# Hybrid attention and DeltaNet layer on eight cores: normalised transposes made one superblock ahead, convolution groups split per pair of heads

## The chip, the cores and the metric

One Trainium2 chip, all eight cores, one launch. Each core runs the same program on its own quarter of one of the two sequences and shares nothing with the others. The time is that of the slowest core in device microseconds (us). The engines are named as in the profile: PE (TensorE matmul), PEld (its weight load), DVE (VectorE), ACT (ScalarE), POOL (GpSimd), SP (which issues the DMAs). Each engine takes its instructions in the order in which the program has them and waits on semaphores for the others.

## The reference

For x of 2 x 8192 x 1024 the layer is

```python
u   = rms_norm(h)
p   = u @ w_in                       # attn q,k,v | delta q,k,v | out-gate | decay, beta
A   = chunked_rel_attention(...)     # own chunk of 64 and the 8 before
dq, dk, dv = silu(causal_conv4(dqkv)) per channel; q, k L2-normalised
B   = gated_delta_rule(dq, dk, dv, g, beta)    # chunked, S carried along the sequence
h   = h + concat[rms_norm(A), rms_norm(B) * silu(gate)] @ w_out
h   = h + relu(rms_norm(h) @ w_ff1)**2 @ w_ff2
```

The delta rule carries a state S of 128 x 128 per head along the whole sequence: `v_new = T^-1 (beta v - ...)`, `S = S * decay + k_tail^T v_new`, where T is a unit lower triangular matrix of one block.

## The kernel before

**Tiling.** A sequence has 8192 tokens and four cores; each core owns 2048 tokens. Because S has to be carried from the start, a core also runs all 6144 positions ahead of its own (zeros where there are none). Work goes by superblocks of 256 tokens (`SBT`): `npre` = 24 ahead of the own ones and `nown` = 8 own, each of two blocks of 128 tokens (`TT` = 2).

**Stages.** The first 22 superblocks make up the deep phase (`deep` true in the loop of L389): only the state is needed, so only keys and values of the delta rule are worked. The other 10 make up the second phase, with attention and queries. Then comes the MLP (L907 on). Between them all engines meet in a barrier and weights are loaded.

**What one superblock needs in the deep phase.**

- `S1` (L495): load x, normalise it into `ub` (bf16), transpose it with 16 PE transposes through the one PSUM tile `psT` into `uT` (eight slices of 128 x 256; a slice is copied out by DVE or ACT in turn before the next two transposes may use `psT`). Then it spawns `S1grp` for keys (group 1) and values (group 2) and `S1ab` (decay and beta).
- `S1grp` (L517) goes through its four heads one after the other. For a head: eight projection matmuls into one of the two PSUM banks of `next_pp`, an ACT copy into `prw`, four DVE instructions for the convolution into `cv`, three ACT instructions and a DVE product for SiLU into `cs`; for keys also the square on POOL (`sq`), a matmul with ones, two ACT instructions and a DVE product into `dkT`; for values a POOL copy into `dvT`. After the four heads come eight transposes through `psT` and one ACT copy into `Ktm` or `Vtm`.
- `S2` (L594), one per block: decays (`dsm`, `Gb`, `Lm`), the matrix `At` (four DVE instructions), and its inverse by six doubling levels. At a level PE makes the next `At` (copied by ACT) and `Bt` (copied by DVE), then the product into `XB` (added by DVE). Then POOL makes `Vb` and `Kd`.
- `S3a` (L673), one per block: the state: `Rr` on DVE, product with `XB`, `Vn` on ACT, product with `Kd`, `Sst` on DVE, `Sbf` on ACT.

**What sets the order.** All of these are Python generators; a `yield` ends a hop. `run_round` (L858) keeps a list of live generators with a time each, takes the one with the least time, lets it emit one hop, and gives it the finish time that a table of durations in `Prog.op` yields. The hops' order of emission is the order of every engine's instructions. In the deep phase round R (L884) runs `S34pair(R-1)`, the two `S2` of superblock R and `S1(R+1)`. A round here means one pass of that loop: from a round's first product of `Rr` and `XB` on PE to the next round's.

**Lines of the profile.** Most instructions are recorded in helpers: `mm` is L251, `tr` (transposes) L255, `act` L261 and L264, `tten` L271, `ts` L275, `stt` L282, `cp` on DVE and POOL L289. So rows are told apart by tile names.

Of the kernel before, what the change touches and what calls it, by code (L numbers as in the profile page):

```python
# [14 lines left out]
SBT = 256  # L15
# [188 lines left out]
def build_program(npre, nown, debug=None):  # L204
# [18 lines left out]
    with root:  # L223
# [165 lines left out]
        for ph, (sb_lo, sb_hi, deep) in enumerate(phases):  # L389
          with ExitStack() as s1:  # L390
# [3 lines left out]
            NS2 = 2 if deep else 1  # L394
            if deep:
# [99 lines left out]
            def S1(sb):  # L495
                A = sb % NA
                att = sb >= npre - 2
# [8 lines left out]
                for kt in range(8):  # L506
                    for tt in range(TT):
                        tr(psT[:, tt * 128:(tt + 1) * 128], ub[tt][:, kt * 128:(kt + 1) * 128], ident_bf[:])
                    cp("act" if kt % 2 else "dve", uT[A][:, kt, :], psT[:, 0:SBT])
# [7 lines left out]
            def S1grp(sb, grp):  # L517
                A = sb % NA
                pw, cv_, cs_, sq_, sd_ = prw[grp], cv[grp], cs[grp], sq[grp], cv[grp]
                for h in range(4):  # L520
# [3 lines left out]
                    for kt in range(8):  # L524
                        mm(pp[:, 0:SBT], Wc(kt, c0, c0 + 128), uT[A][:, kt, :], start=(kt == 0), stop=(kt == 7))
# [19 lines left out]
                if grp > 0:  # L545
                    srcT, dst = (dkT[A], Ktm[A]) if grp == 1 else (dvT, Vtm[A])
                    for h in range(4):
                        for tt in range(TT):
                            tr(psT[:, (h * TT + tt) * 128:(h * TT + tt + 1) * 128], srcT[h][:, tt * 128:(tt + 1) * 128], ident_bf[:])
                    cp("act", dst[:].rearrange("p h t d -> p (h t d)"), psT[:, 0:4 * TT * 128])  # L550
                    yield

            def S1ab(sb):
                A = sb % NA
                att = sb >= npre - 2
                for tt in range(TT):
# [14 lines left out]
                if att:  # L571
                    slot = sb % NR
                    kr, sq_, sd_ = kraw[0], sq[3], sd2[3]
                    for p_ in range(4):
                        pp = next_pp()
                        c0 = 512 + 128 * p_
                        for kt in range(8):
                            mm(pp[:, 0:SBT], Wc(kt, c0, c0 + 128), uT[A][:, kt, :], start=(kt == 0), stop=(kt == 7))
# [94 lines left out]
            def S3a(blk):  # L673
# [48 lines left out]
                for kt in range(8):  # L722
                    mm(pg[:, 0:512], uT[A][:, kt, tsl], Win[:, kt, 3072:3584], start=(kt == 0), stop=(kt == 7))
# [6 lines left out]
            def S4att(blk):  # L730
# [151 lines left out]
            run_round([(S1(sb_lo), 1)])  # L882
            if deep:
                for R in range(sb_lo, sb_hi + 1):  # L884
# [8 lines left out]
            else:  # L893
                for r_ in range(sb_lo * TT, sb_hi * TT + 1):
# [153 lines left out]
```

How the kernel before makes its waits and increments, by code:

```python
                    def body(e):  # L187
                        for o in self.ops[eng]:
                            for t in o["waits"]:
                                s, v = resolve(t)
                                e.wait_ge(sems[s], v)
                            if o["fn"] is not None:
                                ins = o["fn"](e)
                                if o["inc"] is not None:
                                    ins.then_inc(sems[o["inc"][0]], o["inc"][1])
```

## Time and profile before

| | us |
|---|---|
| median of 3 runs (5144.63 to 5278.28) | 5154.27 |
| the profiled execution, its own time | 5154.27 |
| its span on the slowest core | 5152.7 |
| around the span | 1.6 |
| spans of the eight cores | 5133.7 to 5152.7 |

The profile is of core 5. Busy time is given per engine; "idle before" is the time in which an engine stood still ahead of an instruction, with what ended that time. The granted clock is a share of 2.4 GHz and has two levels in the rows, 0.50 and 1.00; a value between is a mean over a stretch. The deep phase lies between about 66 and 2235 us of the span, the second phase and its weight loads between there and about 4400, the MLP behind it. Both 320.22 and 2177.80 are starts of a round; 19 rounds lie between them, and at 2177.80 begins the round that runs the last `S2` pair and no `S1`.

### The profile page before, as it was taken

How to read it: one execution, taken by the hardware profiler on the slowest of the kernel's cores; microseconds unless marked ns; L12 is line 12 of the kernel's file. 1: busy time of each engine (PE TensorE's matmuls, PEld its weight loads, DVE VectorE, ACT ScalarE, POOL GpSimd, SP SyncE). 2: the span in 40 equal slices, each digit the busy share in tenths (PEclk: the TensorE clock that was granted, in tenths of full speed). 3: DMA queues.
4: the chain of work that ended last, by engine and by line, in shares of the span. 5: the costliest groups of instructions: out<-in, count | busy, mean ns of one | idle time of the engine just before them, and what ended most of it. 6: DMA issues, size and time to landing. Idle time of an engine off the chain costs nothing.

```text
span 5152.7 us, 70102 instructions; the slowest of 8 cores (5133.7 to 5152.7 us)
## 1 busy us (share of the span) xinstructions
PE 3061.5 (59%) x21974; PEld 2520.4 (49%) x21974; DVE 2001.7 (39%) x4664; ACT 1757.9 (34%) x4182; POOL 668.1 (13%) x1406
## 2 busy tenths in 40 slices
PE   1666666666666666634555645555555555067878
PEld 1666666666566566533444434344444444044545
DVE  2455555555555545523444343434444443100000
ACT  2333433333433333323333333333333332222221
POOL 0111111111111111101110110101001010022322
PEclk9777777777777777766777777777777777578889
DMA  2000000000000000040000000000000000610000
GB/s 65 17 9 9 17 9 9 17 9 9 17 9 9 17 9 9 5 152 28 9 9 9 16 10 25 9 17 9 17 25 9 17 9 17 233 57 33 17 33 25
DMA packets 32509, 133.47 MB, mean 26 GB/s; under 512 B 5776, under 2 KB 5776, under 8 KB 29072
## 3 DMA queue, kind: packets, MB, share of 16 engines
q1 hardware_dynamic: 32144, 128.99, 7.4%
q8 instruction: 182, 2.98, 0.2%
q14 instruction: 183, 1.50, 0.1%
HBM read 112.18 MB, written 16.78 MB: 25 GB/s over the span
## 4 chain that ended last, share of the span: by engine, by line
PE 38%; DVE 22%; ACT 17%; issue 13%; DMA 6%; POOL 2%; DVEq 1%; ACTq 1%; SPq 0%; POOLq 0%
PE ps L251 36%; DVE cv L282 8%; ACT cs L261 6%; DVE cv L275 2%; PE psT L255 2%; DMA fstg<-w_ff 2%; ACT PTa L261 2%; ACT cv L261 2%; DVE Sst L282 2%; DMA stg<-w_in 1%; DVE Lm L282 1%; DVEq L191 1%; ACT gsm L261 1%; DMA xt<-xs 1%; DVE At L282 1%
## 5 line engine op out<-in xcount | busy, mean ns | idle before, releaser
L251 PE MATMUL ps<-XB,At 128*128 128x128 f32 x3072 | 486.1, 309 | 131.9 <-ACT At L261 85.2
L251 PE MATMUL ps<-At,Bt 128*128 128x128 f32 x3072 | 514.2, 322 | 19.8 <-ACT Bt L261 19.1
L251 PEld LDWEIGHTS ps<-XB,At 128*128 128x128 f32 x3072 | 432.6, 218 | 162.8 <-issue 158.9
L251 PE MATMUL ps<-uT,Win 128*128 128x256 bf16 (+1 forms) x3168 | 449.8, 302 | 101.6 <-DVE ab L289 75.9
L251 PEld LDWEIGHTS ps<-At,Bt 128*128 128x128 f32 x3072 | 469.9, 234 | 27.9 <-issue 24.6
L282 DVE SCALAR_TENSOR_TENSOR cv<-prw,smallt,cv 128x256 f32<-128x256 f32 x876 | 438.2, 500 | 93.2 <-DVE cv L282 1.8
L251 PEld LDWEIGHTS ps<-uT,Win 128*128 128x128 bf16 x3168 | 324.7, 111 | 183.3 <-issue 114.7
L289 DVE COPY Bt<-ps 128x512 f32<-128x512 f32 x320 | 220.1, 688 | 474.8 <-PE ps L251 460.2
L251 PE MATMUL ps<-Bt,At 128*128 128x128 f32 x2560 | 396.7, 306 | 1.9 <-DVE XB L271 0.9
L261 ACT ACTIVATE cs<-cv 128x256 f32<-128x256 f32 x292 | 121.5, 416 | 776.7 <-DVE cv L282 772.4
L251 PEld LDWEIGHTS ps<-Bt,At 128*128 128x128 f32 x2560 | 370.1, 222 | 4.2 <-issue 4.0
L261 ACT ACTIVATE At<-ps 128x512 f32<-128x512 f32 x384 | 226.6, 590 | 387.1 <-PE ps L251 387.0
L271 DVE TENSOR_TENSOR XB<-ps,XB 128x512 f32<-128x512 f32 x384 | 263.7, 687 | 242.4 <-PE ps L251 241.8
L271 DVE TENSOR_TENSOR cs<-cv,cs 128x256 f32<-128x256 f32 x292 | 124.2, 425 | 498.9 <-ACT cs L261 494.8
L251 PE MATMUL ps<-sq,ones_bf 128*128 128x256 bf16 x164 | 54.3, 349 | 369.0 <-POOL sq L271 276.1
L255 PE MATMUL psT<-ident_bf,ub 128*128 128x128 bf16 x512 | 101.7, 286 | 283.6 <-DVE uT L289 183.9
L261 ACT ACTIVATE cs<-cs 128x256 f32<-128x256 f32 x584 | 243.1, 416 | 55.1 <-ACT cs L261 2.2
L251 PE MATMUL ps<-vaug,PTa 128*128 128x65 bf16 x640 | 50.0, 204 | 354.0 <-ACT PTa L261 354.0
L527 POOL COPY prw<-halo 128x3 f32<-128x3 f32 x292 | 57.4, 197 | 1477.9 <-ACT prw L261 1468.1
L251 PE MATMUL ps<-nT,W 128*128 128x256 bf16 x2048 | 245.1, 286 | 5.2 <-ACT nT L261 5.2
L251 PE MATMUL ps<-W,aT 128*128 128x512 bf16 x1024 | 222.3, 379 | 12.5 <-POOL aT L271 12.5
L271 POOL TENSOR_TENSOR aT<-rz 128x256 bf16<-128x256 f32 x256 | 156.7, 612 | 561.4 <-ACT rz L261 556.3
(169 smaller groups left out, 4859.1 us busy)
## 6 DMA issues: line engine op xcount, KB each, us to landing
xt<-xs SPq DMA_DIRECT2D x64, 512.0 KB, 3.6
fstg<-w_ff SPq DMA_DIRECT2D x32, 1024.0 KB, 5.8
stg<-w_in SPq DMA_DIRECT2D x8, 1796.0 KB, 8.8
xres<-xs SPq DMA_DIRECT2D x16, 512.0 KB, 3.7
out<-xres SPq DMA_DIRECT2D x16, 512.0 KB, 2.8
hh<-out SPq DMA_DIRECT2D x16, 512.0 KB, 5.2
out<-obuf SPq DMA_DIRECT2D x16, 512.0 KB, 2.9
stg<-w_in SPq DMA_DIRECT2D x8, 768.0 KB, 4.3
```

What stands on the lines that cost most here:

```text
L191: e.wait_ge(sems[s], v)
L251: P.op("pe", lambda e: e.matmul(out, lhsT=lhsT, rhs=rhs, start=start, stop=stop, skip_group_check=skip), r=[lhsT, rhs], w=[out], dur=d_)
L255: P.op("pe", lambda e: e.transpose(out=out, in_=in_, identity=ident), r=[in_, ident], w=[out], dur=0.3 if in_.dtype == F32 else 0.16)
L261: P.op("act", lambda e: e.activation(out=out, in_=in_, func=func, bias=bias, scale=scale), r=[in_, bias, scale], w=[out], dur=d_)
L271: P.op(eng, lambda e: e.tensor_tensor(out=out, in0=in0, in1=in1, op=op), r=[in0, in1], w=[out], dur=edur(eng, out))
L275: P.op(eng, lambda e: e.tensor_scalar(out=out, in0=in0, scalar1=s1, scalar2=None, op0=op0), r=[in0, s1], w=[out], dur=edur(eng, out))
L282: P.op("dve", lambda e: e.scalar_tensor_tensor(out=out, in0=in0, scalar=scalar, in1=in1, op0=op0, op1=op1), r=[in0, scalar, in1], w=[out], ...
L289: P.op(eng, lambda e: e.tensor_copy(out=out, in_=in_), r=[in_], w=[out], dur=edur(eng, out))
L527: P.op("pool", lambda e, pw=pw, ft=ft: e.tensor_copy(out=pw[:, 0:3], in_=halo[:, ft, :]), r=[(halo, ft)], w=[pw])
```

## The change

`S1` is cut in two for the deep phase. `S1pre` loads, normalises and transposes into `uT`; it is now run for superblock R+2 in round R, beside `S1spawn(R+1)`, which starts the groups of superblock R+1 on the `uT` made a round earlier. `uT` has four buffers instead of three. The groups of keys and values are each split into two of two heads, with buffers `prw`, `cv`, `cs`, `sq` of their own; a group now transposes its own two heads and copies 512 columns out. The second phase keeps its groups and its order. Nothing is computed otherwise.

```diff
+            NU = NA + 1 if deep else NA
+            NG = 6 if deep else 3
...
-                groups = [S1grp(sb, 1), S1grp(sb, 2), S1ab(sb)]
-                if sb >= npre - 1:
-                    groups.insert(0, S1grp(sb, 0))
-                yield ("spawn", groups)
...
+            def S1groups(sb):
+                if deep:
+                    gl = [S1grp(sb, 1, 0, 2, 0), S1grp(sb, 1, 2, 4, 1), S1grp(sb, 2, 0, 2, 2), S1grp(sb, 2, 2, 4, 3), S1ab(sb)]
...
+            def S1spawn(sb):
+                yield ("spawn", S1groups(sb))
+
+            def S1grp(sb, grp, h_lo, h_hi, gid):
...
+                U = sb % NU
+                pw, cv_, cs_, sq_, sd_ = prw[gid], cv[gid], cs[gid], sq[gid], cv[gid]
+                for h in range(h_lo, h_hi):
...
-                    cp("act", dst[:].rearrange("p h t d -> p (h t d)"), psT[:, 0:4 * TT * 128])
+                    cp("act", dst[:, h_lo:h_hi, :, :].rearrange("p h t d -> p (h t d)"), psT[:, 0:nh * TT * 128])
...
-                        gens.append((S1(R + 1), 1))
+                        gens.append((S1spawn(R + 1), 1))
+                    if R + 2 < sb_hi:
+                        gens.append((S1pre(R + 2), 1))
```

What this does to the engines' queues is seen in a round in the middle of the deep phase. The names carry their numbers here: cv1 and cs1 belong to a key chain and cv2 and cs2 to a value chain before; after, chains 0 and 1 are keys and 2 and 3 are values. First DVE before, around the second pair of heads; XB and Bt belong to the doubling levels.

```order
L271 TENSOR_TENSOR XB0_0<-ps6,XB0_0 128x512
L271 TENSOR_TENSOR dkT1_0_0<-cs1_0,cv1_0 128x256
L271 TENSOR_TENSOR XB1_0<-ps2,XB1_0 128x512
L289 COPY Bt0_1_0<-ps5 128x512
L275 TENSOR_SCALAR cv2_0<-prw2_0,smallt 128x256
L282 SCALAR_TENSOR_TENSOR cv2_0<-prw2_0,smallt,cv2_0 128x256 x3
L271 TENSOR_TENSOR cs2_0<-cv2_0,cs2_0 128x256
L289 COPY Bt1_1_0<-ps2 128x512
L271 TENSOR_TENSOR XB0_0<-ps3,XB0_0 128x512
L275 TENSOR_SCALAR cv1_0<-prw1_0,smallt 128x256
L282 SCALAR_TENSOR_TENSOR cv1_0<-prw1_0,smallt,cv1_0 128x256 x3
L271 TENSOR_TENSOR cs1_0<-cv1_0,cs1_0 128x256
```

Now the same engine after: the last two of the first four heads, which follow two more of the same kind, and what stands behind them.

```order
L275 TENSOR_SCALAR cv2_0<-prw2_0,smallt 128x256
L282 SCALAR_TENSOR_TENSOR cv2_0<-prw2_0,smallt,cv2_0 128x256 x3
L271 TENSOR_TENSOR cs2_0<-cv2_0,cs2_0 128x256
L275 TENSOR_SCALAR cv3_0<-prw3_0,smallt 128x256
L282 SCALAR_TENSOR_TENSOR cv3_0<-prw3_0,smallt,cv3_0 128x256 x3
L271 TENSOR_TENSOR cs3_0<-cv3_0,cs3_0 128x256
L289 COPY ab1_0<-ps0 128x8
L271 TENSOR_TENSOR gsm0_1_0<-ab1_0,smallt 128x4
L271 TENSOR_TENSOR gsm0_1_0<-gsm0_1_0,smallt 128x4
L275 TENSOR_SCALAR gsm0_1_0<-gsm0_1_0 128x4
L282 SCALAR_TENSOR_TENSOR Sst<-Sst,dsm0_0,ps4 128x128 x4
L282 SCALAR_TENSOR_TENSOR Lm0_0<-ps3,dsm2_0,maskP 128x128 x4
```

Before, heads and doubling levels take turns on DVE. After, all eight heads stand ahead of the doubling levels in two runs of four: four ahead of the first `Sst` and `Lm`, four behind `At`. From the first `Bt` copy of level 2 to the last `XB` of level 6 no row of `S1` is left on DVE.

The second place is PE at doubling level 1, after the change. Block 0's first products stand ahead of the last four transposes of `ub`, block 1's behind them.

```order
L251 MATMUL ps1<-sq0_0,ones_bf 128x256
L251 MATMUL ps3<-At0_0_0,Bt0_0_0 128x128 x4
L251 MATMUL ps5<-Bt0_0_0,At0_0_0 128x128 x4
L255 MATMUL psT<-ident_bf,ub0_0 128x128
L255 MATMUL psT<-ident_bf,ub1_0 128x128
L255 MATMUL psT<-ident_bf,ub0_0 128x128
L255 MATMUL psT<-ident_bf,ub1_0 128x128
L251 MATMUL ps6<-At1_0_0,Bt1_0_0 128x128 x4
L251 MATMUL ps2<-Bt1_0_0,At1_0_0 128x128 x4
L255 MATMUL psT<-ident_bf,dvT0_0 128x128 x2
L255 MATMUL psT<-ident_bf,dvT1_0 128x128 x2
```

And the DVE rows that these wait for: the copy of the slice of `uT` between the two `Bt`.

```order
L271 TENSOR_TENSOR cs3_0<-cv3_0,cs3_0 128x256
L282 SCALAR_TENSOR_TENSOR Sst<-Sst,dsm3_0,ps4 128x128 x4
L271 TENSOR_TENSOR dkT2_1_0<-cs0_0,cv0_0 128x256
L289 COPY Bt0_1_0<-ps5 128x512
L289 COPY uT2_0<-psT 128x256
L289 COPY Bt1_1_0<-ps2 128x512
L271 TENSOR_TENSOR dkT2_3_0<-cs1_0,cv1_0 128x256
L271 TENSOR_TENSOR XB0_0<-ps3,XB0_0 128x512
```

Before, the `ub` transposes stand at the same place of level 1, but no convolution is ahead of the copies that free `psT`. After, those copies have `cs3`, `Sst` and `dkT` ahead of them.

## Rows read from the trace of the kernel before

**Rows 1.** Page, parts 1 and 2: busy time; PE and its granted clock in 40 slices.

```profile
PE 3061.5 (59%) x21974; PEld 2520.4 (49%) x21974; DVE 2001.7 (39%) x4664; ACT 1757.9 (34%) x4182; POOL 668.1 (13%) x1406
...
PE   1666666666666666634555645555555555067878
...
PEclk9777777777777777766777777777777777578889
```

**Rows 2.** Stretches of the deep phase; the first row names the columns.

```profile
core 5: us, PE busy (x) PEld busy (x) DVE busy (x) ACT busy (x) POOL busy (x), PEclk, DMA share, GB/s
320.22:2177.80 1857.58, 1251.50 (x8740) 1150.63 (x8741) 942.10 (x2262) 702.25 (x1726) 254.06 (x570) 0.77 0.04 11
1197.74:1296.56 98.82, 67.23 (x461) 61.97 (x461) 49.60 (x120) 36.95 (x91) 13.22 (x30) 0.76 0.04 11
1394.17:1487.73 93.56, 63.11 (x460) 57.92 (x461) 49.80 (x120) 37.01 (x92) 13.49 (x30) 0.79 0.04 12
2177.80:2228.15 50.35, 42.13 (x336) 41.05 (x337) 27.70 (x61) 12.86 (x26) 6.57 (x7) 0.86 0.00 1
2178.00:2182.00 4.00, 4.00 (x20) 4.00 (x21) 1.37 (x6) 1.20 (x5) 0.00 (x0) 0.50 0.00 0
2196.00:2226.00 30.00, 29.81 (x267) 29.46 (x265) 14.83 (x22) 7.44 (x13) 5.30 (x6) 1.00 0.01 1
```

**Rows 3.** DVE groups between 320.22 and 2177.80: busy us, mean ns | idle before.

```profile
L289 DVE COPY Bt<-ps 128x512 f32<-128x512 f32 x190 | 130.5, 687 | 220.3 <-PE ps L251 210.7 <-PE psT L255 9.6
L271 DVE TENSOR_TENSOR cs<-cv,cs 128x256 f32<-128x256 f32 x152 | 64.7, 425 | 257.6 <-ACT cs L261 253.5 <-ACT At L261 2.1 <-ACT prw L261 2.0
L271 DVE TENSOR_TENSOR dkT<-cs,cv 128x256 bf16<-128x256 f32 x76 | 36.0, 473 | 81.2 <-ACT cv L261 81.2
L289 DVE COPY uT<-psT 128x256 bf16<-128x256 bf16 x76 | 21.4, 282 | 0.5 <-issue 0.3
L275 DVE TENSOR_SCALAR ub<-xt,nss 128x1024 bf16<-128x1024 f32 x19 | 14.2, 747 | 0.0
```

**Rows 4.** Timeline of the round without S1, 2177.80 to 2228.15, DVE and PE.

```profile
2177.80 2.04 PE L251 MATMUL ps<-Rr,XB 128*128 128x128 f32 x8 [0.36 <-DVE dsm L289]
...
2183.03 1.70 DVE L282 SCALAR_TENSOR_TENSOR Sst<-Sst,dsm,ps 128x128 f32<-128x128 f32 x4 [0.64 <-PE ps L251]
...
2189.51 3.32 DVE L282 SCALAR_TENSOR_TENSOR At<-ps,gsm,Lm 128x128 f32<-128x128 f32 x8
...
2199.55 0.69 DVE L271 TENSOR_TENSOR XB<-ps,XB 128x512 f32<-128x512 f32 x1 [0.20 <-PE ps L251]
...
2224.80 0.69 DVE L271 TENSOR_TENSOR XB<-ps,XB 128x512 f32<-128x512 f32 x1 [2.15 <-PE ps L251]
...
2228.15 1.13 PE L251 MATMUL ps<-Rr,XB 128*128 128x128 f32 x8 [2.34 <-DVE Rr L282]
```

**Rows 5.** Timeline, first superblock alone: one head (93 us), one decay chain (78 us).

```profile
78.75 0.17 DVE L289 COPY ab<-ps 128x8 f32<-128x8 f32 x1 [5.01 <-PE ps L251]
...
81.04 0.17 DVE L275 TENSOR_SCALAR gsm<-gsm 128x4 f32<-128x4 f32 x1 [1.00 <-ACT gsm L261]
...
93.44 0.35 DVE L275 TENSOR_SCALAR cv<-prw,smallt 128x256 f32<-128x256 f32 x1 [0.17 <-POOL prw L527]
93.90 1.66 DVE L282 SCALAR_TENSOR_TENSOR cv<-prw,smallt,cv 128x256 f32<-128x256 f32 x3
...
97.24 0.42 DVE L271 TENSOR_TENSOR cs<-cv,cs 128x256 f32<-128x256 f32 x1 [1.68 <-ACT cs L261]
97.58 0.35 DVE L275 TENSOR_SCALAR cv<-prw,smallt 128x256 f32<-128x256 f32 x1
```

**Rows 6.** Timeline, end of an S1: a key norm with nothing ahead of it on DVE.

```profile
1194.16 0.60 DVE L271 TENSOR_TENSOR dkT<-cs,cv 128x256 bf16<-128x256 f32 x1 [1.83 <-ACT cv L261]
```

**Rows 7.** Waits between 320.22 and 2177.80: us in total, times, longest.

```profile
PE psT L255 <- DVE uT L289: 84.3, 76, 1.6
```

More of the change, by code:

```diff
@@ L508, in S1 @@
                         tr(psT[:, tt * 128:(tt + 1) * 128], ub[tt][:, kt * 128:(kt + 1) * 128], ident_bf[:])
-                    cp("act" if kt % 2 else "dve", uT[A][:, kt, :], psT[:, 0:SBT])
+                    cp("act" if kt % 2 else "dve", uT[U][:, kt, :], psT[:, 0:SBT])
                     if kt % 2:
                         yield
-                groups = [S1grp(sb, 1), S1grp(sb, 2), S1ab(sb)]
-                if sb >= npre - 1:
-                    groups.insert(0, S1grp(sb, 0))
-                yield ("spawn", groups)
-            def S1grp(sb, grp):
+            def S1groups(sb):
+                if deep:
+                    gl = [S1grp(sb, 1, 0, 2, 0), S1grp(sb, 1, 2, 4, 1), S1grp(sb, 2, 0, 2, 2), S1grp(sb, 2, 2, 4, 3), S1ab(sb)]
+                else:
+                    gl = [S1grp(sb, 1, 0, 4, 1), S1grp(sb, 2, 0, 4, 2), S1ab(sb)]
+                    if sb >= npre - 1:
+                        gl.insert(0, S1grp(sb, 0, 0, 4, 0))
+                return gl
+            def S1(sb):
+                yield from S1pre(sb)
+                yield ("spawn", S1groups(sb))
+            def S1spawn(sb):
+                yield ("spawn", S1groups(sb))
+            def S1grp(sb, grp, h_lo, h_hi, gid):
                 A = sb % NA
-                pw, cv_, cs_, sq_, sd_ = prw[grp], cv[grp], cs[grp], sq[grp], cv[grp]
-                for h in range(4):
+                U = sb % NU
+                pw, cv_, cs_, sq_, sd_ = prw[gid], cv[gid], cs[gid], sq[gid], cv[gid]
+                for h in range(h_lo, h_hi):
                     ft = 4 * grp + h
@@ L546, in S1grp @@
                     srcT, dst = (dkT[A], Ktm[A]) if grp == 1 else (dvT, Vtm[A])
-                    for h in range(4):
+                    nh = h_hi - h_lo
+                    for h in range(h_lo, h_hi):
                         for tt in range(TT):
-                            tr(psT[:, (h * TT + tt) * 128:(h * TT + tt + 1) * 128], srcT[h][:, tt * 128:(tt + 1) * 128], ident_bf[:])
-                    cp("act", dst[:].rearrange("p h t d -> p (h t d)"), psT[:, 0:4 * TT * 128])
+                            o_ = ((h - h_lo) * TT + tt) * 128
+                            tr(psT[:, o_:o_ + 128], srcT[h][:, tt * 128:(tt + 1) * 128], ident_bf[:])
+                    cp("act", dst[:, h_lo:h_hi, :, :].rearrange("p h t d -> p (h t d)"), psT[:, 0:nh * TT * 128])
                     yield
@@ L722, in S3a @@
                 for kt in range(8):
-                    mm(pg[:, 0:512], uT[A][:, kt, tsl], Win[:, kt, 3072:3584], start=(kt == 0), stop=(kt == 7))
+                    mm(pg[:, 0:512], uT[sb % NU][:, kt, tsl], Win[:, kt, 3072:3584], start=(kt == 0), stop=(kt == 7))
                 silu_(sg[:], pg[:, 0:512], sg[:])
```

36 lines of the change are left out of this document (20 added, 16 removed).

## The prediction

> **What bounds the kernel now.** I read the page first [rows 1]. No engine is full: PE 59%, DVE 39%, ACT 34%. The slices show three parts, and the change touches only the first, the deep phase, whose PE line reads 6 in most slices. So nothing can be concluded from a sum of busy times; the deep phase is a chain, and the chain has to be found.
>
> Next I cut the deep phase into rounds [rows 2]. Between 320.22 and 2177.80 lie 19 rounds in 1857.58 us, so 97.8 us each. Most look like 1197.74 to 1296.56 (98.8 us), a few like 1394.17 to 1487.73 (93.6 us). The shorter one has the same number of matmuls and almost the same DVE time, but a granted clock of 0.79 instead of 0.76. The last round, from 2177.80, runs S2 and S3a without any S1 and takes 50.35 us. So S1 adds 97.8 - 50.35 = 47.4 us to a round. That is the number the change has to lower.
>
> Third, the groups on DVE [rows 3]. Two idle times stand out. One is 257.6 us over 152 SiLU products (cs), 1.7 us each, ended by ACT: DVE sends the convolution off, the next instruction in its queue needs three ACT instructions on it, and nothing behind may pass. The other is 220.3 us over 190 Bt copies, 11.6 us a round, ended by PE: the doubling levels make DVE wait for matmuls. In the kernel before, heads and levels take turns in the queue, so a part of these level waits is spent on convolutions.
>
> **The change part by part.** I work it out on DVE, as the round without S1 plus what S1 puts into the DVE queue at its new places. After the change the whole of S1 stands outside levels 2 to 6, so its rows simply add, except where I say otherwise.
>
> The base is 50.35 us [rows 2]. Its parts matter later: At is complete at 2189.51 + 3.32 = 2192.83, the first XB sum of level 1 starts at 2199.55, that of level 6 at 2224.80 [rows 4]. So levels 2 to 6 cost 25.25 us, with PE busy 29.81 of 30.00 us at clock 1.00 [rows 2]. Nothing of S1 fits in there for PE, but DVE has 14.83 us of work in those 30: a convolution would fit, and the change leaves none there.
>
> 1. Heads. From one convolution to the next in the first superblock, where S1 runs alone, it is 97.58 - 93.44 = 4.14 us, 1.68 of it the wait for ACT [rows 5]. Eight heads: 33.1 us. Splitting the groups makes four independent chains, but the queue still holds each SiLU product right behind its convolution, so no other chain fills the 1.68 us.
> 2. Decay chains. From the copy of ab to the last instruction 81.04 + 0.17 - 78.75 = 2.46 us, twice: 4.9 us [rows 5].
> 3. Key norms. dkT waits on average 81.2 / 76 = 1.07 us for ACT [rows 3], and 1.83 us where nothing else stood ahead of it in DVE's queue [rows 6]. Now the first two come together, then the other two after Sst, all with an empty DVE queue; I take 1.8 us of wait and 0.47 of work each, four times: 9.1 us. By the mean of the row it would be 6.2.
> 4. uT copies 4 x 0.28 = 1.1 us and ub 0.75 us [rows 3]: 1.9 us. They were in the round before too. That they belong to a later superblock takes nothing off the queue. The load of x, on SP's queue, keeps its two issues per round.
> 5. Sst of the second block is 1.70 us [rows 4]. In the base it lies under level 1; now it stands behind the eighth head: 1.7 us.
> 6. Level 1. In the base it takes 2199.55 - 2192.83 = 6.7 us from At. Block 0's share now runs beside the second four heads. Block 1's waits behind the last transposes of ub, which need psT, which a DVE copy behind the eighth head, Sst and dkT frees. Then come two products, four matmuls each of a 1.1 to 2.0 us form [rows 4], the Bt copies of 0.69 us twice, and the wait for the first product with XB: about 2 x 1.8 + 1.4 + 1.5 = 6.5 us. Replaced 6.7, added 6.5: -0.2.
> 7. The wait ahead of Sst in the base, 0.64 us [rows 4], and as much again that DVE waits there for ACT's decays by my estimate, vanish under the first four heads: -1.3.
> 8. Behind level 1 stand two pairs of key transposes and level 2 may begin at the low clock: 0.4 us if not, 3 to 4.5 us if PE is at half speed through both (priced in rival 1); I take 0.8, near the end that the base shows.
>
> Sum: 50.35 + 33.1 + 4.9 + 9.1 + 1.9 + 1.7 - 0.2 - 1.3 + 0.8 = 100.4. Walking the same rows with every wait between DVE and ACT, I find another 1.5 us in small gaps (ACT busy with the squares and ub while the second head waits, two projections on PE ahead of Rr). I take 102 us a round against 97.8. Bounds: 97.5 if dkT waits only 1.07 us and those gaps close; 106 with PE at half clock wherever it sits on the chain.
>
> The ACT copies into Ktm and Vtm become four of 512 columns instead of two of 1024. They lie beside the doubling matmuls, where ACT is busy for 7.44 of 30 us [rows 2], and I cost them at nothing; without that cover a round would grow by what two more instructions cost to start, well under 1 us. The larger buffers cost no time.
>
> How often: 21 rounds carry an S1. 21 x (102 - 97.8) = 88 us. The prologue runs the same eight heads in two runs of four and the next superblock's ub beside them: between -8 us (four chains for the waits of two) and +3; I take -3. The second phase and the MLP keep their order. The profiled execution took 5154.27 us, which is also the median shown: 5154 + 88 - 3 = 5239, say 5240 us.
>
> **Where the skill speaks.** The same eight matmuls of Rr and XB take 2.04 us at 2177.80 and 1.13 us at 2228.15 [rows 4]; the clock is 0.50 in the 4 us behind the first and 1.00 in the 30 us ahead of the second [rows 2]. The Trainium skill, "TensorE: Matmul & The Clock Gate", section "Part 1: The HAM clock gate", says that half rate is the default and activity releases it, and that idle time brings it back. It speaks against this change: the first four heads leave PE with almost nothing for some 15 us. By the rule each stretch behind such a hole starts slow, which is rival 1; the trace agrees in kind. If the clock stayed up, the two products of step 6 would cost 2 x 0.9 us less, and the round would be nearer 100.
>
> **Rivals.**
>
> 1. Cold PE. The holes under the two runs of heads put PE at half clock beyond what step 6 has. Price: eight matmuls take 2.04 - 1.13 = 0.91 us more [rows 4], and on the chain there are five such groups more (a projection ahead of Rr, two of transposes of At, two first products with XB): 4.5 us less the 0.8 of step 8, so 105.7 a round: 21 x 7.9 - 3 = +163, 5317 us. For it: the clock of 0.50 at 2178 to 2182. Against: from 2196 on it is 1.00 without a break [rows 2].
> 2. A wash. The key norms wait as long as before (9.1 - 6.2 = 2.9 us less than I took), for which the mean of the row speaks [rows 3]; against it, before the change other rows of DVE are worked during that wait. 102 - 2.9 = 99.1 a round, 21 x 1.3 - 3 = +24, 5178 us.
> 3. Faster. One mechanism: the chain from the eighth head to level 1 is not there, because block 1's first products are not held by psT. The 84.3 us of PE waiting for uT copies over 19 rounds, 76 times and never over 1.6 us [rows 7], speak for a short hold. If also dkT finds its ACT result ready, the round loses 9.1 - 1.9 = 7.2 us and 2.3 us of the 6.5 of level 1, because a part of it slips under the heads: 102 - 9.5 = 92.5, 21 x (-5.3) - 3 = -114, 5040 us. It decides from the point where more than 4.2 us of my additions are absent. Against it: the longest wait of 1.6 was measured with no convolution ahead of the copy, and the DVE queue now has one.
>
> **How the numbers follow.** My forecast, 100.5 to 103.5 a round, is 5208 to 5271 us: 0.35. Rival 1: 0.26. Rival 2: 0.24. Rival 3: 0.15. A difference of 2% (103 us) is about what a measurement of this kernel can tell from none. Over 5257 lie rival 1 and about a third of the forecast: 0.38. Rival 3 passes -2% in two of three cases: 0.10. The rest, 0.52, is within 2%. The range leaves out what lies below 5110, which is most of rival 3, and what lies above 5325, a third of rival 1; the forecast and rivals 1 and 2, which share its sign, have 5165 to 5320 by themselves.
>
> **What would show it.** Right: rounds of about 102 us; eight heads in two runs of about 16.5 us on DVE with PE almost idle in the first; levels 2 to 6 in about 25 us at clock 1.00; idle time ahead of cs still 1.7 us each; PE waiting for a uT copy for over 5 us once or twice a round instead of four times about 1.1 us. Wrong: rounds below 97.8 us, dkT waits under 1 us, or heads less than 4 us apart on DVE; if the heads keep 4.14 us and the round is still short, then the base and S1 overlap somewhere I took as a sum.

## The result and the profile after

The changed kernel takes 5338.59 us in the median of 12 runs (5269.22 to 5382.3), the kernel before, run beside it, 5155.23 us (5144.63 to 5278.28). The ratio is 1.026, with an interval of 1.0214 to 1.0299: slower, by more than 2%, to which I had given a chance of 0.38. In some executions the cores of one die run at a lower clock and take longer, so the ratios leave out executions in which this makes over 1%, and in the profiled execution I read core 5, on the die that ran at the higher clock. The span of core 5 grew from 5152.7 to 5257.6 us.

The page of core 5, parts 1 and 2: busy time of the engines, then PE and its granted clock in 40 slices.

```profile
PE 2872.0 (55%) x21974; PEld 2347.0 (45%) x21974; DVE 2056.4 (39%) x4664; ACT 1784.1 (34%) x4226; POOL 685.6 (13%) x1406
...
PE   1455645655564565461555555465554556158778
...
PEclk8777767777777777775777778777787777579889
```

Against [rows 1] DVE's busy time grew by 55 us, half of what the core lost, and PE's busy time even fell by 189.5 us with as many matmuls. So the busy times alone do not tell where the time went, and the rounds have to be read.

Stretches of core 5 (the first row names the columns): 19 rounds together; one round; in it, from the first head to the second key norm; the first products of level 1; levels 2 to 6.

```profile
core 5: us, PE busy (x) PEld busy (x) DVE busy (x) ACT busy (x) POOL busy (x), PEclk, DMA share, GB/s
236.10:2189.11 1953.01, 1078.08 (x8746) 991.55 (x8744) 992.52 (x2260) 725.25 (x1763) 270.68 (x570) 0.75 0.04 11
1164.96:1267.18 102.22, 56.78 (x467) 52.38 (x463) 52.30 (x119) 38.25 (x93) 14.29 (x31) 0.75 0.04 11
1169.67:1198.91 29.24, 3.25 (x18) 2.22 (x19) 14.66 (x40) 12.80 (x33) 1.62 (x3) 0.52 0.06 18
...
1217.10:1220.80 3.70, 3.70 (x19) 3.61 (x18) 1.84 (x4) 1.25 (x3) 0.61 (x1) 0.50 0.02 7
1237.00:1262.00 25.00, 25.00 (x224) 24.81 (x222) 12.15 (x18) 7.39 (x12) 0.00 (x0) 1.00 0.01 1
```

19 rounds take 1953.01 us, 102.8 each, where [rows 2] have 97.8. From the first head to the second key norm PE has 3.25 us of work in 29.24. The deep phase ends with a barrier matmul, at 2344.2 us against 2239.7: +104.5. From there to the barrier at the end of the second phase it is +4.4, and behind that -4.0. Nearly the whole loss of this core lies in the deep phase.

One round of the deep phase on DVE, and the transposes of `ub` on PE, from the timeline (start, duration, engine, line, operation; in brackets the idle time ahead and what ended it).

```profile
1169.67 0.35 DVE L275 TENSOR_SCALAR cv<-prw,smallt 128x256 f32<-128x256 f32 x1
1170.13 1.66 DVE L282 SCALAR_TENSOR_TENSOR cv<-prw,smallt,cv 128x256 f32<-128x256 f32 x3
1173.47 0.43 DVE L271 TENSOR_TENSOR cs<-cv,cs 128x256 f32<-128x256 f32 x1 [1.68 <-ACT cs L261]
...
1186.69 0.16 DVE L289 COPY ab<-ps 128x8 f32<-128x8 f32 x1
...
1196.40 0.37 PE L255 MATMUL psT<-ident_bf,ub 128*128 128x128 bf16 x2 [19.75 <-DVE uT L289]
...
1204.30 0.34 DVE L275 TENSOR_SCALAR cv<-prw,smallt 128x256 f32<-128x256 f32 x1
...
1212.73 1.40 DVE L275 TENSOR_SCALAR cv<-prw,smallt 128x256 f32<-128x256 f32 x1
1214.23 2.86 DVE L282 SCALAR_TENSOR_TENSOR cv<-prw,smallt,cv 128x256 f32<-128x256 f32 x3
...
1223.45 1.69 DVE L282 SCALAR_TENSOR_TENSOR Sst<-Sst,dsm,ps 128x128 f32<-128x128 f32 x4
...
1228.28 0.37 PE L255 MATMUL psT<-ident_bf,ub 128*128 128x128 bf16 x2 [7.24 <-DVE uT L289]
...
1236.21 0.69 DVE L271 TENSOR_TENSOR XB<-ps,XB 128x512 f32<-128x512 f32 x1 [1.61 <-PE ps L251]
...
1261.61 0.69 DVE L271 TENSOR_TENSOR XB<-ps,XB 128x512 f32<-128x512 f32 x1 [2.17 <-PE ps L251]
```

The eight heads stand in two runs, 1169.67 to 1186.69 and 1204.30 to 1223.45. Each SiLU product still waits some 1.7 us for ACT. PE's two longest waits for a copy of `uT`, 19.75 and 7.24 us, end with copies that stand behind heads. Levels 2 to 6 have DVE to themselves, 25.4 us.

The waits of these 19 rounds (us in total, times, longest), the rows that answer to [rows 3, 7]:

```profile
PE psT L255 <- DVE uT L289: 643.8, 76, 20.4
...
DVE cs L271 <- ACT cs L261: 263.0, 152, 2.2
...
DVE Bt L289 <- PE ps L251: 246.2, 171, 4.1
...
DVE dkT L271 <- ACT cv L261: 118.2, 76, 1.9
DVE XB L271 <- PE ps L251: 113.7, 195, 2.8
...
DVE Rr L282 <- PE ps L251: 12.1, 19, 0.7
```

The last two of these in the kernel before, between 320.22 and 2177.80:

```profile
DVE XB L271 <- PE ps L251: 52.0, 72, 1.7
...
DVE Rr L282 <- PE ps L251: 20.4, 19, 1.1
```

The wait for ACT ahead of `cs` is what it was. Those for `Bt`, `dkT` and `XB` grew. PE's wait for `uT` grew from 84.3 to 643.8 us.

### The profile page after: what moved, and what is told of

The parts are those of the page before. It is cut to its first block, busy times and chain, and to the rows that moved or that the text cites. A ratio compares the mean times of both kernels' runs of the same rounds, so it can differ in the third digit from the quotient of the medians.

```text
span 5329.0 us, 70266 instructions; the slowest of 8 cores (5257.6 to 5329.0 us)
## 1 busy us (share of the span) xinstructions
PE 2940.4 (55%) x21974; PEld 2384.7 (45%) x21974; DVE 2055.6 (39%) x4664; ACT 1784.8 (33%) x4226; POOL 686.1 (13%) x1406
## 4 chain that ended last, share of the span: by engine, by line
PE 42%; DVE 21%; ACT 17%; issue 12%; DMA 5%; DVEq 1%; ACTq 1%; POOL 0%; SPq 0%; POOLq 0%
PE ps L251 40%; DVE cv L282 8%; ACT cs L261 6%; PE psT L255 2%; DVE cv L275 2%; DMA fstg<-w_ff 2%; ACT PTa L261 2%; DVE Lm L282 2%; DVE Sst L282 2%; DMA stg<-w_in 1%; ACT cv L261 1%; DVE At L282 1%; ACT gsm L261 1%; DVEq L191 1%; DVE Rr L282 1%
## 5 line engine op out<-in xcount | busy, mean ns | idle before, releaser
L282 DVE SCALAR_TENSOR_TENSOR cv<-prw,smallt,cv 128x256 f32<-128x256 f32 x876 | 472.0, 539 | 96.7 <-DVE cv L282 4.6
L251 PE MATMUL ps<-uT,Win 128*128 128x256 bf16 (+1 forms) x3168 | 480.8, 320 | 35.9 <-ACT cv L261 16.6
L251 PE MATMUL ps<-At,Bt 128*128 128x128 f32 x3072 | 478.1, 307 | 20.7 <-ACT Bt L261 20.4
L255 PEld LDWEIGHTS psT<-ident_bf,ub 128*128 128x128 bf16 x512 | 45.7, 110 | 919.3 <-issue 914.9
L251 PEld LDWEIGHTS ps<-At,Bt 128*128 128x128 f32 x3072 | 434.1, 219 | 27.7 <-issue 25.9
L251 PE MATMUL ps<-XB,At 128*128 128x128 f32 x3072 | 418.1, 289 | 6.5 <-ACT At L261 4.8
L251 PEld LDWEIGHTS ps<-uT,Win 128*128 128x128 bf16 x3168 | 342.9, 117 | 132.4 <-issue 46.6
L251 PEld LDWEIGHTS ps<-XB,At 128*128 128x128 f32 x3072 | 387.1, 202 | 12.3 <-issue 10.5
L251 PE MATMUL ps<-W,aT 128*128 128x512 bf16 x1024 | 246.2, 408 | 11.7 <-POOL aT L271 11.7
L251 PEld LDWEIGHTS ps<-nT,W 128*128 128x128 bf16 x2048 | 217.9, 107 | 48.5 <-issue 7.0
```

What stands on the lines that cost most here:

```text
L251: P.op("pe", lambda e: e.matmul(out, lhsT=lhsT, rhs=rhs, start=start, stop=stop, skip_group_check=skip), r=[lhsT, rhs], w=[out], dur=d_)
L255: P.op("pe", lambda e: e.transpose(out=out, in_=in_, identity=ident), r=[in_, ident], w=[out], dur=0.3 if in_.dtype == F32 else 0.16)
L282: P.op("dve", lambda e: e.scalar_tensor_tensor(out=out, in0=in0, scalar=scalar, in1=in1, op0=op0, op1=op1), r=[in0, scalar, in1], w=[out], ...
```

## The experiments

Three theories stood at the start. A: DVE's queue is the chain, and the loss comes because the heads no longer lie between the doubling levels, where DVE waits for PE anyway. B: the early transposes are to blame by themselves, because they hold `psT` and so PE. C: PE's half clock, or waits that no order can fill. All rounds below are means over 19 rounds between two starts of a first product of `Rr` and `XB`, on one core (core 5 in before, after, e8, e10, e13 and e14, core 1 in e1, e2, e4b, e5b and e7, core 2 in e9, 3 in e6, 0 in e15). DVE's busy and idle time of a round come from the same stretch.

| kernel | stretch, us | round | DVE busy | DVE idle | median, us | ratio to before (95%) |
|---|---|---|---|---|---|---|
| before | 223.1 to 2080.7 | 97.8 | 49.6 | 48.1 | 5155.23 | |
| after | 236.1 to 2189.1 | 102.8 | 52.2 | 50.6 | 5338.59 | 1.026 (1.021 to 1.030) |
| e1_split | 228.0 to 2109.0 | 99.0 | 50.0 | 49.0 | 5206.82 | 1.006 (1.002 to 1.010) |
| e2_prefetch | 228.2 to 2170.7 | 102.2 | 49.5 | 52.7 | 5283.17 | 1.018 (1.010 to 1.027) |
| e13_heads_back | 224.6 to 2054.8 | 96.3 | 49.6 | 46.7 | 5154.70 | 0.997 (0.993 to 1.001) |
| e6_ut_act | 232.8 to 2180.3 | 102.5 | 50.8 | 51.7 | 5274.91 | 1.020 (1.017 to 1.023) |
| e9_key_hop | 240.0 to 2141.5 | 100.1 | 50.0 | 50.1 | 5226.98 | 1.013 (1.008 to 1.017) |
| e10_warm | 236.3 to 2250.9 | 106.0 | 52.2 | 53.8 | 5337.48 | 1.035 (1.033 to 1.038) |
| e5b_before_hop | 222.5 to 1991.5 | 93.1 | 49.7 | 43.4 | 5104.25 | 0.984 (0.977 to 0.991) |
| e4b_after_hop | 209.5 to 1869.9 | 87.4 | 49.8 | 37.6 | 4945.86 | 0.955 (0.948 to 0.962) |
| e7_split_hop | 199.5 to 1884.6 | 88.7 | 48.6 | 40.1 | 4986.28 | 0.965 (0.960 to 0.971) |
| e8_prefetch_hop | 218.7 to 1814.3 | 84.0 | 48.2 | 35.8 | 4867.95 | 0.941 (0.938 to 0.945) |
| e14_best | 206.8 to 1926.3 | 90.5 | 50.4 | 40.1 | 4934.10 | 0.958 (0.956 to 0.959) |
| e15_hop_both | 212.8 to 1802.0 | 83.6 | 48.2 | 35.5 | 4824.98 | 0.933 (0.927 to 0.939) |

DVE's work is nearly the same in all of them, 48 to 52 us. What differs most is how long it stands still, 35.5 to 53.8 us. The changed kernel itself is an exception: of its 5.0 us a round over before, 2.6 are busy time, and the last section says what makes most of them. For the readings below, here is the order of one round on DVE in ten of these kernels, one letter for a run of equal instructions (`C` convolution of a head, `s` its SiLU product, `k` key norm, `u` copy into `uT`, `b` the cast into `ub`, `S` state, `L` `Lm`, `R` `Rr`, `A` `At`, `B` and `X` the `Bt` copies and `XB` sums of the levels, `a g` decay chain, `G d` the decays of `S2`).

```
before  RdGdGbddddSLRuAAuSuBuBXagggXBCsCsagggBXkXBCsBXCsXBkCsBXBCsBXkCsXCsXk
e13     RdGdGbddddSLRuAAuSuBuBXagggXBCsCsagggBXkXBCsBXCsXBkCsBXBCsBXkCsXCsXk
e1      RdGdGbddddSLRuAAuSuBuBXagggXBCsCsCsCsagggBXkkXBCsBXCsCsCsXBkkBXBX
e2      RdGdGbagggddddCsCsagggSLkuRAAuCsCsuSkBuBXCsCsBkXCsBCsXkBXBX
after   RdGdGbagggddddCsCsCsCsagggSLkukRAAuCsCsuCsCsSkBuBkXBXBXBXBX
e9      RdGdGbagggddddCsCsCsCsagggSLuRAAukukCsuCsSBCsCsuXBkkXBXBXBX
e5b     RdGdGbddddSLRuAAuSuBuBXagggXBCCagggBXsXBkBXCBCBsXsBXkCXBsXCXskCXsCsk
e7      RdGdGbddddSLRuAAuSuBuBXagggXBCCCCagggBXsXBkkBXCCBCCBsXsBXkkXBX
e4b     RdGdGbagggddddCCCCagggSLsusRAkAkuCCSBCBCusXsXsBkBkXBXBXBX
e8      RdGdGbagggddddCCagggSLsusRAkAuCuSBsCBuXsXBkCBXBsXCXBBsCXkBBsXCBskX
```

**The change in two halves.** First the split alone, then the early transposes alone.

```diff
-            NU = NA + 1 if deep else NA
+            NU = NA
...
-                        gens.append((S1spawn(R + 1), 1))
-                    if R + 2 < sb_hi:
-                        gens.append((S1pre(R + 2), 1))
+                        gens.append((S1(R + 1), 1))
```

> Groups split per pair of heads, but S1pre stays in the round of its groups (three uT). Theory A (the loss comes from heads that no longer lie between the doubling levels, wherever that comes from): the two runs of four heads now start at level 2 and level 3, so they fill a part of the level waits, but levels 4 to 6 stay empty: 98 to 101 us a round, 5155 to 5220 us. Theory B (the loss comes from the early transposes, which hold psT in the middle of the round): gone here, so not slower than before, 5100 to 5155 us.

```diff
-            NG = 6 if deep else 3
+            NG = 3
...
-                if deep:
-                    gl = [S1grp(sb, 1, 0, 2, 0), S1grp(sb, 1, 2, 4, 1), S1grp(sb, 2, 0, 2, 2), S1grp(sb, 2, 2, 4, 3), S1ab(sb)]
-                else:
-                    gl = [S1grp(sb, 1, 0, 4, 1), S1grp(sb, 2, 0, 4, 2), S1ab(sb)]
...
+                gl = [S1grp(sb, 1, 0, 4, 1), S1grp(sb, 2, 0, 4, 2), S1ab(sb)]
```

> Transposes made one superblock earlier, but groups of four heads as before. Theory A: two heads come ahead of the first Sst, two behind At, and four between levels 1 and 4, which fill level waits: 96 to 99 us a round, 5110 to 5180 us. Theory B (the early transposes hold psT): PE waits for uT copies as after the change, 101 to 103 us a round, 5220 to 5265 us.

The split alone takes 99.0 us a round and 5207 us, as A had it; the early transposes alone take 102.2 a round, both together 102.8. So nearly all of the loss is in the early transposes, at the value that I had written beside theory B. My expectation under A was at fault: I had thought that four-head groups would keep their place between the levels, but the order shows that half of the heads stand ahead of the second `S` in e2. The other half does stand between the levels, and still e2 loses 4.4 of the 5.0 us: the loss does not go by the number of heads that left the levels, and what each place costs is not worked out here. A and B had not been told apart.

**The heads put back.** In e2, the groups of a round are given a later start in the planner's time.

```diff
-                live = [[now, i, g] for i, (g, w) in enumerate(gens)]
+                late = max(P.efree.values())
+                live = [[now if w == 1 else late + w, i, g] for i, (g, w) in enumerate(gens)]
...
-                        gens.append((S1spawn(R + 1), 1))
+                        gens.append((S1spawn(R + 1), 30))
```

> Early transposes with groups of four heads (the run that cost 4.6 us a round), but the planner may start the heads of a round only 30 us of its own time after the round's start. That puts every instruction of a full round on DVE and on PE back into the order of the kernel before; what stays of the change is that the transposes serve the superblock after next. Theory A (the place of the heads in the queues is the whole cost): rounds of 97 to 98.5 us as before, time 5140 to 5175. Theory B (the early transposes cost by themselves): rounds of 100 to 103, time 5210 to 5280.

96.3 us a round, and no measurable difference to before. The transposes are still made a round early; the queues of a full round are in the order of before, and with that the loss is gone. The waits of e2, and then of e13, for `uT`:

```profile
PE psT L255 <- DVE uT L289: 393.8, 76, 11.9
```

```profile
PE psT L255 <- DVE uT L289: 85.1, 76, 1.6
```

The hold of `psT` goes with the place of the heads. It is not a property of early transposes. Theory A is shown in this, that the place of the heads in the queues makes the loss, and B falls as it was put.

**The hold moved to ACT.** An attempt to take the hold away with the heads left in place.

```diff
-                    cp("act" if kt % 2 else "dve", uT[U][:, kt, :], psT[:, 0:SBT])
+                    cp("act" if deep or kt % 2 else "dve", uT[U][:, kt, :], psT[:, 0:SBT])
```

> The changed kernel, with the four copies of psT into uT that stood on DVE moved to ACT in the deep phase, so that psT no longer waits for a DVE queue full of heads. Theory H (the hold of psT is on the chain: it keeps PE's key-norm sums and block 1's products back): the wait of PE for a uT copy, 34 us a round over 19 rounds (643.8 us), falls to a few us, the four dkT waits of 1.56 us shrink, level 1 slips under the heads, rounds of 94 to 98 us instead of 102.8, time 5090 to 5190 us. Theory D (DVE's queue is the chain and PE merely waits with it): only the copies themselves, 1.1 us, leave DVE; rounds of 101 to 102.5, time 5230 to 5275.

A miss as a test. The round is 102.5, and PE waits as long as in the changed kernel, now for ACT, whose queue has the `cs` instructions of the same heads ahead of the copy. What the hold by itself would cost with the heads ahead of it stays open.

```profile
PE psT L255 <- ACT uT L261: 633.5, 76, 19.8
```

**The clock.**

```diff
+                    if deep and kt == 0 and sb > sb_lo + 1:
+                        pf = psb[(pcnt[0] + 1) % 2]
+                        for f_ in range(200):
+                            P.op("pe", lambda e, pf=pf: e.matmul(pf[:, 0:128], lhsT=ident_bf[:], rhs=ident_bf[:], start=True, stop=True),
+                                 r=[ident_bf], w=[pf], dur=0.0)
```

> The changed kernel, with 200 more small matmuls (128x128 on a constant, into a PSUM bank that holds nothing) put in PE's queue once a round, between the first two pairs of transposes of ub, where PE waits some 20 us for psT under the second run of heads. The theory of the clock (rival 1 and steps 6 and 8 of the prediction: the products of level 1 and the projections ahead of Rr run at half clock, and they stand on the chain): with PE busy in the hole the first products of level 1 take 1.1 us instead of 2.0, and the round is 2 to 4 us shorter, 99 to 101 us, time 5190 to 5230. Rival (DVE's queue decides, the half clock lies beside it): 102 to 103.5 us a round, 5255 to 5290. If the added matmuls themselves run late, the round grows above 104.

The added matmuls could not start at the hole's beginning: their bank still held the second `ab`, which DVE reads behind the first four heads, and that is what ended the wait in the timeline:

```profile
1213.23 14.15 PE L514 MATMUL ps<-ident_bf 128*128 128x128 bf16 x200 [10.36 <-DVE ab L289]
```

They started late and ended late, and the round grew to 106.0. Still, the stretches tell something (the columns are those above): the second half of the added matmuls; the transposes and projections behind them; two projections further on; the first products of level 1.

```profile
1220.00:1227.20 7.20, 7.20 (x133) 7.20 (x131) 0.90 (x3) 1.32 (x3) 0.00 (x0) 1.00 0.01 2
1227.20:1229.50 2.30, 2.30 (x29) 2.11 (x26) 0.58 (x2) 1.35 (x4) 0.28 (x2) 1.00 0.00 0
1234.70:1238.10 3.40, 3.40 (x18) 2.40 (x17) 1.46 (x3) 1.56 (x5) 0.31 (x2) 0.50 0.02 5
1247.50:1251.30 3.80, 3.80 (x19) 3.66 (x18) 1.94 (x5) 1.25 (x3) 0.61 (x1) 0.50 0.01 2
```

Right behind the added work PE runs at 1.00, and eight projection matmuls take 1.04 us where the same ones take 1.91 in the changed kernel. What this is worth is read on DVE, at the `Rr` that needs these matmuls, in e10:

```profile
1227.22 0.28 PE L255 MATMUL psT<-ident_bf,ub 128*128 128x128 bf16 x2
...
1229.27 1.71 DVE L282 SCALAR_TENSOR_TENSOR Rr<-ps,dsm,Vb 128x128 f32<-128x128 f32 x4
...
1234.56 0.37 PE L255 MATMUL psT<-ident_bf,ub 128*128 128x128 bf16 x2 [4.87 <-DVE uT L289]
```

and in the changed kernel, where the transposes start at 1196.40:

```profile
1199.23 1.72 DVE L282 SCALAR_TENSOR_TENSOR Rr<-ps,dsm,Vb 128x128 f32<-128x128 f32 x4 [0.66 <-PE ps L251]
```

`Rr` starts 2.05 us behind the first transposes after the hole in e10 and 2.83 us in the changed kernel, where it waits for PE. So ahead of `Rr` the half clock costs 0.78 us of DVE's queue. It is no part of the loss, since `Rr` waited for PE in the kernel before too, and longer (20.4 us in 19 rounds for 12.1). After 4.87 us of waiting the clock is 0.50 again, and so at level 1. What the clock costs at level 1 was not reached and stays open, and with it the rest of the half of theory C that speaks of the clock.

**The waits themselves.** These kernels let the planner put something between an ACT chain and the DVE product that needs it. The first of them changes the SiLU product, in the deep phase only, in both kernels (the expectation of the second speaks of both phases; the edit holds for the deep phase alone).

```diff
-                    silu_(cs_[:], cv_[:], cs_[:])
+                    if deep:
+                        act(cs_[:], cv_[:], AF.Exp, scale=-1.0)
+                        act(cs_[:], cs_[:], AF.Ln, bias=1.0)
+                        act(cs_[:], cs_[:], AF.Exp, scale=-1.0)
+                        yield
+                        tten("dve", cs_[:], cv_[:], cs_[:], ALU.mult)
+                    else:
+                        silu_(cs_[:], cv_[:], cs_[:])
```

> The changed kernel with one more hop boundary in the deep phase: the SiLU product on DVE is emitted in the next hop, so that the four chains' convolutions stand one behind the other and the products come later. Theory A with step 1 of the prediction (1.7 us of wait at each of eight heads because nothing stands between a convolution and its product): about 8 x 1.7 = 13 us a round less than after, 89 to 92 us a round, 5010 to 5080 us. Theory C (four chains never had the waits to fill, the round is bound by PE at half clock): within 3 us of after, 5200 us and more.

> The kernel before with the same hop boundary in both phases. If the 1.7 us at each product are on the chain there too: up to 13 us a round in the deep phase and a few in the second, 4850 to 5000 us. If the level waits only take their place: 5100 to 5155 us.

One `yield` takes 15.4 us off a round of the changed kernel, 13.0 of them idle and 2.4 busy time of DVE, more than the eight waits of 1.7 that it removes, and 4.7 off the kernel before. In the changed kernel the row of `cs` waiting for ACT is gone from the waits, and `dkT` waits 0.9 us a round instead of 6.2:

```profile
DVE Bt L289 <- PE ps L251: 187.1, 146, 4.6
DVE uT L289 <- PE psT L255: 151.4, 19, 8.7
...
DVE dkT L271 <- ACT cv L261: 16.4, 36, 0.8
```

The other half of C, waits that no order can fill, falls with this. So the change is slower than before with the products right behind their convolutions, and faster with the products one turn later. Which half of the change is worth that? The same edit on each:

> Groups split in two heads each, no early transposes, and the SiLU product on DVE emitted one turn after its ACT chain in the deep phase (the hop of the run before, put on the split alone). If the split (four chains instead of two to fill a wait) is what made the hop worth 15.7 us a round on the changed kernel and only 5.1 on the kernel before: rounds of 87 to 89.5 us, time 4940 to 5000. If it is the early transposes: rounds of 91.5 to 94, time 5030 to 5100.

> Early transposes with groups of four heads as before, and the same hop in the deep phase. If the split is what made the hop worth more: rounds of 91.5 to 95 us, time 5030 to 5110. If it is the early transposes: rounds of 87 to 89.5, time 4940 to 5000. If both are needed together: both this and the split with the hop stay above 91 us.

88.7 and 84.0: each half gains with the hop, the early transposes more, and both together (87.4) are worse than the early transposes alone. I had not expected that. The orders give a reading: in e8 three heads lie among the decays, `L` and `A`, and five between the levels; in e4b six stand ahead of the second `S`, and levels 2 to 6 have no convolution again. In e7 and e5b all eight lie between the levels and none ahead. In this reading a round is short where heads fill both kinds of wait; only the orders and round lengths speak for it, and no run varies the place with all else equal under the hop.

The same idea for the key norm, on the changed kernel:

```diff
+                        if deep:
+                            yield
                         tten("dve", (dqT if grp == 0 else dkT)[A][h][:], cs_[:], sd_[:], ALU.mult)
```

> The changed kernel, with the key-norm product (dkT) on DVE emitted one turn after its two ACT instructions, the SiLU products left where they are. Theory A (DVE's queue is the chain, step 3 of the prediction was sized 1.83 us of wait a head and measured 1.56): the four waits go, rounds of 96 to 98.5 us, time 5130 to 5190. Rival (what comes behind needs dkT at once, so the wait only moves to Bt, XB or Rr): rounds of 101 to 103.5, time 5230 to 5290.

100.1, between the two ranges. The row of `dkT` waiting, 118.2 us in 19 rounds, is gone, 6.2 us a round; the round fell by 2.7. By the table 2.2 of these 2.7 are busy time. The convolutions account for 1.7 of it: their two kinds of instruction take 519 and 389 ns for the 559 and 476 of the changed kernel.

```profile
L282 DVE SCALAR_TENSOR_TENSOR cv<-prw,smallt,cv 128x256 f32<-128x256 f32 x456 | 236.5, 519 | 54.4 <-DVE cv L275 8.8
...
L275 DVE TENSOR_SCALAR cv<-prw,smallt 128x256 f32<-128x256 f32 x152 | 59.2, 389 | 0.0
```

DVE's idle time fell by 0.5 only, because other waits took the place of the one that went:

```profile
DVE XB L271 <- PE ps L251: 155.1, 172, 3.7
...
DVE uT L289 <- PE psT L255: 64.5, 38, 3.4
DVE Rr L282 <- PE ps L251: 63.5, 19, 3.3
```

`XB` waits 2.2 us a round more than in the changed kernel, `Rr` 2.7 (63.5 against 12.1), `uT` 3.4; `Bt` waits 2.3 less (202.9 against 246.2).

**A version that beats both.** First everything together on the early transposes with groups of four: the hop of the SiLU product in both phases (no `if deep`) and that of the key norm. Then the same without the key norm's.

> A version meant to beat both: early transposes, groups of four heads, the hop ahead of the SiLU product in both phases, and the hop ahead of the key-norm product in the deep phase. Expected from the runs so far: the deep phase at 84 us a round (4868 us in all) loses another 1 to 3 us a round by the key-norm hop, and the second phase some 20 to 60 us by its own hop: 4770 to 4840. If the key-norm hop only moves a wait, as two thirds of it did on the changed kernel, and the second phase is not bound by DVE: 4850 to 4880.

> Early transposes, groups of four heads, and the hop ahead of the SiLU product in both phases, without the hop ahead of the key-norm product. From the run with both hops: the key-norm hop cost its deep phase about 6 us a round (90 against 84), and the hop in the second phase gained 51 us there (2102 against 2153). If the two simply come apart: deep phase as at 4868 us, second phase 51 us shorter, 4800 to 4830. If the second phase gained from something else: 4855 to 4880.

Against the changed kernel, beside the groups of four:

```diff
-                    silu_(cs_[:], cv_[:], cs_[:])
+                    act(cs_[:], cv_[:], AF.Exp, scale=-1.0)
+                    act(cs_[:], cs_[:], AF.Ln, bias=1.0)
+                    act(cs_[:], cs_[:], AF.Exp, scale=-1.0)
+                    yield
+                    tten("dve", cs_[:], cv_[:], cs_[:], ALU.mult)
```

The first is a miss, 4934 us: the key-norm hop, worth 2.7 us to the changed kernel, moved the planner's order and cost 6.5 us a round here (90.5 against 84.0). Its second phase, between the barriers, was 51 us shorter than that of e8 (2102 against 2153). The last run keeps that part alone: 4824.98 us, 0.933 of before (0.927 to 0.939), the fastest measured; its second phase takes 2112.

## Why the prediction was right, and where it was not

The forecast was 5240 us, 1.7% over before; the ratio of 1.026 puts the change at about 5290 by before's time. That is within the range and on the side I forecast, but over the 2% that I had given 0.38. On core 5, with +105 us, it is 2.0%. A part of the difference is the choice of the execution: 5152.7 is the longest of the eight cores in the trace before and 5257.6 the shortest in the trace after. In the four quickest of the 12 runs, 5269.22 to 5278.75 us, core 5 took 5266.1 to 5271.8, and these four are 2.2 to 2.4% over before.

- **What bounds.** That DVE's queue is the chain, and S1's rows simply add once they leave the levels, was the base of the sum. The rounds came out at 102.8 for a predicted 102. e13 shows that the loss comes from the place of the heads, and e4b that the waits of the products are lost time.
- **Step 1, heads: 33.1, measured 36.0** in the round shown (17.0 and 19.0 without the `uT` copy between). The waits are as priced, 1.68. The rest is time in the convolutions themselves, beside POOL, which no step had: over the 19 rounds the groups of DVE (busy us, mean ns) show it, here of the changed kernel,

```profile
L282 DVE SCALAR_TENSOR_TENSOR cv<-prw,smallt,cv 128x256 f32<-128x256 f32 x456 | 255.0, 559 | 50.7 <-DVE cv L282 2.7 <-DVE cv L275 1.4
```

  and the same row of the kernel before:

```profile
L282 DVE SCALAR_TENSOR_TENSOR cv<-prw,smallt,cv 128x256 f32<-128x256 f32 x456 | 225.6, 495 | 48.7 <-DVE cv L282 0.9 <-DVE cv L275 0.5
```

- **Step 3, key norms: 9.1, measured 8.1.** A wait of 118.2 / 76 = 1.56 and 0.46 of work, four times. I had taken 1.8 of wait. In e9 these waits went and DVE's idle time fell by 0.5 us only, for `XB`, `Rr` and `uT` wait next.
- **Steps 2, 4 and 5** came as priced: 2.46 and 2.39 for the decay chains, 1.8 for the copies, 1.69 for `Sst`. Of step 7, the waits of the 19 rounds have no row of `Sst` waiting for PE any more.
- **Step 6, level 1: 6.5 added, measured about 7.0** (from the end of the third `dkT`, 1227.33, to the first sum at 1236.21, less the fourth key norm's 1.64 and a `uT` copy of 0.2). The products of level 1 did run at half clock, 0.50, and behind two holds of `psT`.
- **Step 8: 0.8, measured 0.15.** Levels 2 to 6 took 25.40 us for 25.25.
- **Of the 1.5 us of small gaps** one row shows 0.64, `Rr` waiting for PE (12.1 us in 19 rounds); the rest was not found. With the terms as measured the sum is 100.4 + 2.9 - 1.0 + 0.5 - 0.65 + 0.64 = 102.8, the mean of the rounds (the round shown has 102.2). So the forecast of 102 came as close as it did by errors of opposite sign: too little for the heads, which had no contention on DVE, and too much for the key norms, step 8 and the gaps. That part was luck.
- **How often.** 21 rounds with 4.2 us and a prologue of -3 were forecast, 85 us; core 5 lost 104.5. The 19 rounds of the table lost 95.4 for 79.8, the term per round being low by a sixth. Prologue and first round together lost 13.0 us (the first product of `Rr` and `XB` stands at 236.1 for 223.1), for 1.2 in the sum: there the sign of my prologue term was wrong, or the first round dearer, which the trace alone does not part. Behind the 19 rounds core 5 gained 3.9 for a loss of 4.2 in the sum.
- **Rivals.** Of the cold PE's five groups the one ahead of `Rr` came, at 0.78 us by e10, part of what I had put among the small gaps. The transposes of `At` and the first products with `XB` did not come dearer than in the round without `S1`. Here they are in the changed kernel,

```profile
1208.95 1.04 PE L255 MATMUL ps<-ident_f,At 128*128 128x128 f32 x8
...
1234.92 2.00 PE L251 MATMUL ps<-XB,At 128*128 128x128 f32 x16
```

  and in that round of the kernel before:

```profile
2191.58 1.06 PE L255 MATMUL ps<-ident_f,At 128*128 128x128 f32 x4
...
2193.11 1.06 PE L255 MATMUL ps<-ident_f,At 128*128 128x128 f32 x4
...
2198.39 1.95 PE L251 MATMUL ps<-XB,At 128*128 128x128 f32 x16
```

  The Trainium skill, "TensorE: Matmul & The Clock Gate", section "Part 1: The HAM clock gate", has idle time bring the half rate back, and by its rule a stretch behind a long hole starts slow. The clock of 0.50 at 1217 to 1221 agrees. The wash failed by the wait of the key norms, 1.56 us and not 1.07, and the faster rival by the longest `psT` wait, 20.4 us for the 1.6 of [rows 7].
- **What I should have seen** is that the terms 1 and 3 are no property of the change: 1.7 us of wait a head follow from the place of one line, and with it moved the same change goes from 1.026 to 0.955 of before.

## What to carry to other kernels

When a queue holds a product right behind the chain that another engine has to run for it, splitting the work into more chains or starting it earlier does not fill that wait, since the queue lets no other chain pass (1.7 us a head in the kernels before and after, in e1 and in e2): move the product one turn later first, and only then judge a prefetch. A prefetch in a planner moves every instruction that becomes free to go; where those filled a wait on the old spot, that wait comes back. Holding them back cured it here (e13); that giving both places something to do is better still (e8) is a reading that no run isolates. Two hops that each gain alone can cost together (e14 against e15), because each changes the planner's order, so run the combination.

## What the runs showed of the hardware

Convolutions on DVE took longer beside POOL than I had any row for. In the round shown, POOL worked on two sums of 128x512, DVE on a convolution:

```profile
1212.71 2.53 POOL L271 TENSOR_TENSOR XB<-Bt,ident_f 128x512 f32<-128x512 f32 x2 [3.88 <-ACT Bt L261]
```

The convolution's first instruction took 1.40 us instead of 0.35, the three behind it 2.86 instead of 1.66: 2.25 us more beside 2.53 us of POOL. With the squares (`sq`, 0.61 us on POOL) it is 1.84 to 1.91 instead of 1.66. The mean over the 19 rounds is 559 ns for 495 before, and 493 in e2. The Trainium skill, "SBUF — State Buffer", section "Who interferes with whom", says that a DVE instruction with two inputs in SBUF contends with a GpSimd instruction that reads SBUF, and that one of them blocks rather than shares. The 1.20 us more of the three instructions with two inputs agree with that; the first instruction has one tensor as input, and its 1.05 us more are not covered by it. No run here moved POOL's sums away with all else equal, so the price is worked out, not tried: against e2, whose means are 493 and 347 ns for the two kinds of instruction of a convolution, the changed kernel's 559 and 476 make (559 - 493) x 24 + (476 - 347) x 8 ns = 2.6 us a round, and the means before (495 and 439) 0.8.

The other: PE's wait for `psT` kept its length, 33 to 34 us a round, when the copies went from DVE to ACT. ACT's queue has the `cs` instructions of the same heads ahead of the copy, and in e6 these waited 322.5 us for DVE's convolutions in the 19 rounds.
